# Slab fetches in long runs, and plain transposes at a layer boundary with the norm's root multiplied in later

**Profiler page.** One profiled execution on the slowest core, in us unless ns is written; L12 is line 12 of the kernel. 1 busy time (PEld: TensorE's weight loads), 2 busy tenths in 40 slices (PEclk: granted clock), 3 DMA queues, 4 the chain that ended last, 5 costly groups with the idle time before them and its releaser, 6 DMA issues.

```text
span 2232.9 us, 32874 instructions
## 1 busy us (share of the span) xinstructions
PE 2129.9 (95%) x13624; PEld 1792.4 (80%) x13624; DVE 1474.8 (66%) x1865; ACT 948.4 (42%) x1317; POOL 201.0 (9%) x385
## 2 busy tenths in 40 slices
PE   5889999999899999998999999999999999999997
PEld 3668878887798978886888888787777999988876
DVE  0445888885665788864696756667775888455654
ACT  2324655553444655545632222223246544444443
POOL 2211111110011011100010101000100011000000
PEclk9989999999999999999999999999999999999999
DMA  9989787789498687777584636454885788422254
GB/s 359 400 269 299 273 315 246 261 291 267 171 308 322 220 296 255 243 273 265 185 299 152 221 128 208 139 183 151 290 281 192 228 273 297 122 67 67 88 188 132
DMA packets 228477, 514.85 MB, mean 231 GB/s; under 512 B 36448, under 2 KB 40752, under 8 KB 225776
## 3 DMA queue, kind: packets, MB, share of 16 engines
q1 hardware_dynamic: 170320, 300.23, 40.4%
q0 software_dynamic: 54304, 202.79, 26.2%
q10 hardware_dynamic: 3712, 9.84, 1.3%
HBM read 504.37 MB, written 8.43 MB: 230 GB/s over the span
## 4 chain that ended last, share of the span: by engine, by line
PE 47%; DVE 6%; DMA 2%; ACT 2%; issue 1%; DVEq 0%; ACTq 0%
PE ps L789 14%; PE ps L790 14%; PE ps L791 14%; DVE ada_acc L2235 2%; PE ps L1455 1%; DVE wl L2335 1%; DMA ada_raw<-in_ada_w 1%; DMA w_raw<-in_w_out 1%; PE ps L1192 1%; PE ps L1158 1%; PE ps L1447 1%; PE ps L1438 1%; PE ps L845 0%; DMA w_raw<-in_pool_out 0%; ACT wh L1612 0%
## 5 line engine op out<-in xcount | busy, mean ns | idle before, releaser
L2342 DVE TENSOR_TENSOR wl<-w_raw,wh 128x1024 fp32r<-128x1024 f32 x280 | 335.2, 1222 | 237.2 <-ACT wh L1559 236.3
L1559 ACT ACTIVATE wh<-w_raw 128x1024 fp32r<-128x1024 f32 x280 | 291.1, 1056 | 381.6 <-PE ps L791 266.9
L1612 ACT ACTIVATE wh<-w_raw 128x1024 fp32r<-128x1024 f32 x220 | 230.9, 1058 | 420.4 <-PE ps L791 361.2
L789 PE MATMUL ps<-hh,wh 128*128 128x256 f32 x1280 | 372.9, 291 | 10.4 <-DVE hl L2389 7.5
L2335 DVE TENSOR_TENSOR wl<-w_raw,wh 128x1024 fp32r<-128x1024 f32 x220 | 266.7, 1221 | 173.1 <-ACT wh L1612 172.6
L790 PE MATMUL ps<-hh,wl 128*128 128x256 f32 x1280 | 362.6, 283 | 0.0
L791 PE MATMUL ps<-hl,wh 128*128 128x256 f32 x1280 | 362.1, 283 | 0.0
L2235 DVE SCALAR_TENSOR_TENSOR ada_acc<-ada_raw,cpad,ada_acc 128x1024 f32<-128x1024 f32 x264 | 330.9, 1280 | 16.9 <-DMA ada_raw<-in_ada_w 14.9
L789 PEld LDWEIGHTS ps<-hh,wh 128*128 128x128 f32 x1280 | 244.0, 191 | 37.5 <-issue 25.0
L789 PE MATMUL ps<-wh,act_hl 128*128 128x512 f32 x640 | 256.2, 400 | 1.9 <-DVE wl L2335 1.8
L790 PE MATMUL ps<-wh,act_hl 128*128 128x512 f32 x640 | 253.3, 396 | 0.0
(11 more groups left out here) (395 smaller groups left out, 3270.3 us busy)
## 6 DMA issues: line engine op xcount, KB each, us to landing
ada_raw<-in_ada_w POOLq DMA_DIRECT2D x272, 512.0 KB, 5.3
w_raw<-in_w_in SPq DMA_DIRECT2D x208, 512.0 KB, 5.7
w_raw<-in_pool_in SPq DMA_DIRECT2D x72, 512.0 KB, 4.6
w_raw<-in_w_out SPq DMA_DIRECT2D x64, 512.0 KB, 7.0
w_raw<-in_mla_in SPq DMA_DIRECT2D x56, 512.0 KB, 5.0
ada_fourth<-in_ada_w POOLq DMA_DIRECT2D x48, 512.0 KB, 6.4
w_raw<-in_pool_out SPq DMA_DIRECT2D x48, 512.0 KB, 5.3
w_raw<-in_mla_out SPq DMA_DIRECT2D x32, 512.0 KB, 4.0
```

Source lines behind the costliest of these rows:

```text
L789: pe.matmul(dst, ah, bh, start=start, stop=False, skip_group_check=True)
L1559: act.activation(wh[:, g % RING, :], w_raw[:, g % RING, :], ACT.Copy).then_inc(w_hi, 1)
L1612: act.activation(wh[:, r, :], w_raw[:, r, :], ACT.Copy).then_inc(w_hi, 1)
L2342: dve.tensor_tensor(wl[:, g % RING, :], w_raw[:, g % RING, :], wh[:, g % RING, :].bitcast(F32), ALU.subtract).then_inc(w_lo, 1)
```

**Old kernel.**

- median of 3 runs: 2231.46 us (2228.85 to 2237.37)
- profiled execution, its time: 2234.48 us
- profiled execution, its span: 2232.9 us
- TensorE busy: 2129.9 us (95%)
- VectorE busy: 1474.8 us (66%)
- ScalarE busy: 948.4 us (42%)
- mean granted TensorE clock: 0.985
- slab transfers: 32 of 96 KB

**Computes.**

```python
for l in range(DEPTH):                      # DEPTH = 2
    mod = c_act @ w_ada[l] + b_ada[l]
    shift, scale, gate = jnp.split(mod, 3, axis=-1)
    h = _rmsnorm(x, norm_g[l]) * (1.0 + scale[:, None, :]) + shift[:, None, :]
    z = h @ w_in[l]                         # 13 pieces of 512 columns
    ...                                     # Fourier, attention (rel_bias), retention, convolution
    y = jnp.concatenate([o_fft, o_na, o_ret, o_cv], axis=-1) @ w_out[l]
    x = x + gate[:, None, :] * y
# _rmsnorm: x * rsqrt(mean(x * x) + EPS) * g
```

**Change tried.** The slab is fetched by four transfers per layer instead of 16, each of four heads and with contiguous runs of 219 numbers, and the bias is read from it with overlapping rows. The reload of x for the residual comes in four parts instead of one, and the context in two instead of one. In the Fourier steps VectorE's modulation work stands behind that of the mixers. At the boundary, x is transposed with the plain identity in a new order of PSUM banks; the reciprocal root, on its diagonal, is turned into a row on all partitions by a matmul with ones, ScalarE copies it, and VectorE multiplies it in together with the scale; the shift is added by ScalarE and VectorE in the split.

```diff
-SLAB_SLOTS = ({g: 2 for g in range(20, 28)}, {g: 1 for g in range(116, 132)})
+SLAB_SLOTS = ({20: 2, 24: 2}, {116: 2, 120: 2})
+SLAB_RUN = 5 * TAB_C + GRID_W
+EDGE_BANKS = (0, 1, 4, 5, 6, 7, 2, 3)
-ADA_AHEAD = range(8, SMALL_STEP)
+ADA_AHEAD = [t for t in range(8, SMALL_STEP) if t < FFT0 or (t - FFT0) % 2]
...
-            def slab_load(l, h, par):
+            def slab_load(l, half, par):
+                h = 4 * half
...
-                              [[1, GRID_W], [TAB_C, 6], [1, GRID_W]])
-                sp.dma_start(slab_v[par * GRID_W:(par + 1) * GRID_W, h], src).then_inc(slab_in, 16)
+                              [[1, GRID_W], [TAB_R * TAB_C, 4], [1, SLAB_RUN]])
+                sp.dma_start(slab_v[par * GRID_W:(par + 1) * GRID_W, h:h + 4, :], src).then_inc(slab_in, 16)
...
-                        pool.dma_start(x4[:, TT:AT, :], ctx_v).then_inc(b_in, 16)
+                    if l and q in (CTX_AT_, CTX_AT_ + 4):
+                        n = (q - CTX_AT_) // 4
+                        if n:
+                            pool.wait_ge(b_in, 16)
+                        a = slice(n * D // 2, (n + 1) * D // 2)
+                        pool.dma_start(x4[:, TT:AT, a], ctx_v[:, :, a]).then_inc(b_in, 16)
...
-                    for t in range(TT):
-                        pe.wait_ge(xn_ok, 2 + t)
-                        for n in range(8):
-                            for kk in range(2):
+                    pe.wait_ge(res_ok, 3)
+                    for n in range(8):
+                        if n == 6:
+                            pe.wait_ge(xn_ok, 3)
+                            pe.matmul(ps[:, EDGE_BANKS[7], 0:SEQ], ones[:, :], turn_d, start=True, stop=True
+                                      ).then_inc(xn_ok, 1)
+                        if n == 7:
+                            pe.wait_ge(xn_ok, 5)
+                        for kk in range(2):
+                            for t in range(TT):
                                 k = 2 * n + kk
-                                mm = pe.matmul(ps[:, n, kk * SEQ + t * P:kk * SEQ + (t + 1) * P],
-                                               x2[:, t, k * P:(k + 1) * P], turn_d[:, t * P:(t + 1) * P],
-                                               start=True, stop=True)
-                            if t == TT - 1:
-                                mm.then_inc(xT_ps, 1)
+                                mm = pe.matmul(ps[:, EDGE_BANKS[n], kk * SEQ + t * P:kk * SEQ + (t + 1) * P],
+                                               x2[:, t, k * P:(k + 1) * P], ident, start=True, stop=True)
+                        mm.then_inc(xT_ps, 1)
...
-                                pe.wait_ge(ht_ok, l * 8 + 4)
+                                pe.wait_ge(ht_ok, l * 8 + 2)
+                        if l and p == 1 and s == 0:
+                            pe.wait_ge(ht_ok, l * 8 + 8)
...
+                    act.wait_ge(xn_ok, 4)
+                    act.activation(folded, ps[:, EDGE_BANKS[7], 0:SEQ], ACT.Copy).then_inc(xn_ok, 1)
...
+                            ins = act.activation(hh[:, k, :], ht[:, n % 2, kk * SEQ:(kk + 1) * SEQ], ACT.Identity,
+                                                 bias=mod[:, 0, k:k + 1])
...
+                def x_again(q):
+                    a = slice(q * GRP, (q + 1) * GRP)
+                    if q:
+                        act.wait_ge(x_back, l * 64 + 16 * q)
+                    act.dma_start(x2[:, :, a], (x_save if l else x).rearrange("(t p) n -> p t n", p=P)[:, :, a]
+                                  ).then_inc(x_back, 16)
...
-                        act.dma_start(x2, (x_save if l else x).rearrange("(t p) n -> p t n", p=P)).then_inc(x_back, 16)
+                        x_again(0)
...
+                    if t in (OUT_STEP + 2, OUT_STEP + 4, OUT_STEP + 6):
+                        x_again((t - OUT_STEP) // 2)
...
+                        ins = dve.scalar_tensor_tensor(dst, src, mod[:, 0, 16 + k:17 + k], folded, ALU.mult, ALU.mult)
...
+                        ins = dve.scalar_tensor_tensor(hl[:, k, :], ht[:, n % 2, kk * SEQ:(kk + 1) * SEQ],
+                                                       mod[:, 0, k:k + 1], hh[:, k, :].bitcast(F32), ALU.add,
+                                                       ALU.subtract)
```

More of the change, by code:

```diff
@@ L442, in program @@
         u, yc = o[:, 0:4, :], o[:, 12:16, :]
-        slab_v = slab[:, :].rearrange("p (h e c) -> p h e c", h=HEADS, e=6)
+        slab_v = slab[:, 0:HEADS * SLAB_RUN].rearrange("p (h n) -> p h n", h=HEADS)
         norm_t = sp_[:, 0, 0:SEQ]
@@ L1139, in turn_lat @@
                 if n == 0:
-                    pe.wait_ge(xn_ok, DEPTH + 2)
+                    pe.wait_ge(xn_ok, DEPTH + 4)
                     pe.wait_ge(b_ht, 8)
@@ L1174, in turn_new_lat @@
                 if n == 0:
-                    pe.wait_ge(xn_ok, DEPTH + 3)
+                    pe.wait_ge(xn_ok, DEPTH + 5)
                     pe.wait_ge(p_y, 6)
@@ L1579, in squares_c @@
             def squares_c(q):
-                if q == 0:
-                    act.wait_ge(b_in, 16)
-                else:
+                act.wait_ge(b_in, 16 * (q // 2) + 16)
+                if q:
                     act.wait_ge(b_ssq, q)
@@ L1635, in h_his @@
                     act.wait_ge(ht_ok, l * 8 + n + 1)
+                    if 0 < l < DEPTH:
+                        for kk in range(2):
+                            k = 2 * n + kk
+                            ins = act.activation(hh[:, k, :], ht[:, n % 2, kk * SEQ:(kk + 1) * SEQ], ACT.Identity,
+                                                 bias=mod[:, 0, k:k + 1])
+                        ins.then_inc(h_hi, 1)
+                        continue
                     a = act_hl[:, 2 * n * SEQ:(2 * n + 2) * SEQ] if l >= DEPTH else hh[:, 2 * n:2 * n + 2, :].rearrange(
@@ L1867, in _ @@
                     his(0, base + SLOTS_A, (l + 1) * STEPS, (0, 1, 2))
-                    act.wait_ge(res_ok, l * 4 + 4)
             hi(POOL0)
@@ L2287, in residual @@
                 dve.wait_ge(row_ps if q % 2 else row_ok, 32 * l + 16 * (q // 2) + 16)
-                if q == 0:
-                    dve.wait_ge(x_back, l * 16 + 16)
+                dve.wait_ge(x_back, l * 64 + 16 * q + 16)
                 y = bank(2 * (q % 2), 2).rearrange("p (t n) -> p t n", t=TT)
@@ L2307, in last_of_first_layer @@
                 dve.wait_ge(res_ok, 3)
+                dve.wait_ge(x_back, 64)
                 g_ = gt[:, :].rearrange("p (t n) -> p t n", t=TT)
@@ L2365, in ht_of @@
                 dve.wait_ge(xT_ps, l * 8 + (n + 1 if l else 8))
+                if n == 0 and 0 < l < DEPTH:
+                    dve.wait_ge(xn_ok, 5)
                 for kk in range(2):
@@ L2372, in ht_of @@
                     elif l:
-                        src = ps[:, n, kk * SEQ:(kk + 1) * SEQ]
+                        src = ps[:, EDGE_BANKS[n], kk * SEQ:(kk + 1) * SEQ]
                     elif n < 4:
@@ L2377, in ht_of @@
                         src = xT_up[:, (k - 8) * SEQ:(k - 7) * SEQ]
-                    ins = dve.tensor_scalar(ht[:, n % 2, kk * SEQ:(kk + 1) * SEQ], src, mod[:, 0, 16 + k:17 + k],
-                                            mod[:, 0, k:k + 1], ALU.mult, ALU.add)
+                    dst = ht[:, n % 2, kk * SEQ:(kk + 1) * SEQ]
+                    if 0 < l < DEPTH:
+                        ins = dve.scalar_tensor_tensor(dst, src, mod[:, 0, 16 + k:17 + k], folded, ALU.mult, ALU.mult)
+                    else:
+                        ins = dve.tensor_scalar(dst, src, mod[:, 0, 16 + k:17 + k], mod[:, 0, k:k + 1], ALU.mult,
+                                                ALU.add)
                 ins.then_inc(ht_ok, 1)
@@ L2384, in hl_of @@
                 dve.wait_ge(h_hi, l * 8 + n + 1)
+                if 0 < l < DEPTH:
+                    for kk in range(2):
+                        k = 2 * n + kk
+                        ins = dve.scalar_tensor_tensor(hl[:, k, :], ht[:, n % 2, kk * SEQ:(kk + 1) * SEQ],
+                                                       mod[:, 0, k:k + 1], hh[:, k, :].bitcast(F32), ALU.add,
+                                                       ALU.subtract)
+                    ins.then_inc(h_lo, 1)
+                    return
                 a = hh[:, 2 * n:2 * n + 2, :].rearrange("p k t -> p (k t)")
@@ L2488, in mixers_first @@
                             dve.wait_ge(tab_in, 16)
-                            dve.wait_ge(slab_in, l * 256 + 256)
-                        sl_ = slab_v[:, j, :, ::-1]
+                            dve.wait_ge(slab_in, l * 64 + 64)
+                        sl_ = bass.AP(slab[:, :].tensor, j * SLAB_RUN + GRID_W - 1,
+                                      [[HEADS * 6 * GRID_W, P], [TAB_C, 6], [-1, GRID_W]])
                         link_l(dve.tensor_tensor(bm[:, :].rearrange("p (e c) -> p e c", e=6), sl_,
@@ L3094, in _ @@
             link(dve.reciprocal(st[:, 16:16 + TT], st[:, 12:12 + TT]))
-            dve.wait_ge(x_back, 16 * DEPTH + 16)
```

(1 more changed line is left out.)

**Effect.** Change in run time: -1.2%.

The changed kernel takes 2205.3 us as the median of four executions (2202.2 to 2210.62), against 2233.01 us of the kernel before: a ratio of 0.9878, 95% interval 0.985 to 0.9906. That is 27.7 us less, and 2.7 us under the range of the prediction. The profiled execution took 2202.2 us.

What follows compares the result with a forecast made beforehand. TensorE, busy 95% of the span, was taken to set the time. Savings of 5.3 + 4 + 3 + 3 = 15.3 us, taken as 13 for returning modulation-weight waits, gave 2218 us, range 2208 to 2228.

Steps and rivals of the forecast that it cites:

- The waits for split weights: TensorE's waits for split weights, 12.5 us in all: save 4 of 5.0 late in layer 0, some 3 of the other 7.5.
- The discount: Some of the 15.3 us summed savings returns as waits for modulation weights, which stream at their own pace; 13 taken.
- The boundary's start: Between layers 0 and 1, layer 1's first product moves from 605.64 to about 600.3 us: 5.3 us saved.
- The transposes that need only three quarters of x: At the boundary, 24 passes needing the first three column groups take 7.1 us, from about 589.1 to near 596.2.
- what follows them up to the first product: At the boundary: 1 us for root row and copy, 2 for two pairs of scaled blocks, 1 for the first residue.
- VectorE's extra work hides behind the first piece: At layer 1's start, about 0.3 us extra per pair stays hidden, as the first piece's slots take TensorE longer.
- The order of the modulation work: In the Fourier steps, modulation work behind the mixers saves 3 of the 6.4 us of waits behind the Fourier copies.
- x and the context in parts: Together with fewer, longer slab transfers, saves 4 of 5 us late in layer 0 and some 3 of the other 7.5.
- The feared late landing of one of x's four fetches: Strongest way to the other side: one fetch landing late at each residual holds the output steps, for 2245 us.

**Why the prediction was right in direction and missed the size.**

The main cause of the 27.7 us is that the bias slab is no longer fetched in rows of 256 bytes. With the short rows and their sixteen transfers per layer put back and all else kept, the kernel took 2218.03 us, a ratio of 0.9939 instead of 0.9878: 13.6 of some 27 us. With long runs but sixteen transfers per layer it stayed at 0.9874, so the number of transfers does not matter. The long runs also carry 0.7 MB less per layer, by estimate 2 us at 312 GB/s, and no run kept the bytes and changed the rows alone. But between 155 and 165 us, with about the same bytes of the slab in flight (some 0.5 MB before, 0.45 MB after), the DMA engines moved 2.23 MB before and 3.12 MB after, and they were full in both.

**The waits for split weights were sized wrong, and the rest of what the slab cost was put at nothing.** The prediction took the 12.5 us that TensorE waited for weight residues as all that the slab and the parts of x and the context could give, and 7 of it as the gain. Undone, the slab's rows cost 13.6 us and the parts of x and the context 2.9, together 16.5. In layer 0 alone the short rows cost 11 us before the first attention score (191.4 against 180.5 us). TensorE's waits between 130 and 200 us in the kernel before show why that stayed unseen:

```profile
PE ps L845 <- DMA ada_fourth<-in_ada_w: 3.6, 2, 2.2
PE ps L789 <- DVE wl L2342: 2.7, 2, 2.0
PE ps L845 <- DMA ada_raw<-in_ada_w: 1.5, 2, 1.2
```

Only 2.7 of 7.8 us stand under the residues; 5.1 stand under modulation weights, which another queue fetches through the same DMA engines. In the changed kernel 0.6 us are left in that window. Under which name the time stands is not fixed: with the short rows alone put back, 5.8 of 8.5 us in this window stood under the residues, and over the whole span the residue waits rose from 4.4 to 12.6 us. That is 8.2 us, so the sign was there in the row that the prediction read, but not all of the cost. Around the gaps the granted clock also fell, to 0.83 and 0.84 over two stretches of 10 us (1.00 is TensorE's higher level, 2.4 GHz, and 0.50 its lower, 1.2 GHz), and that slowing is in no row of waits. With the short rows put back, TensorE's own busy time was 4.8 us longer. The windows of the kernel before showed both: in these 70 us TensorE was busy for 62.2, at a mean granted clock of 0.92, and started 451 instructions; in the changed kernel it started 547.

The Trainium skill's page "DMA: Bandwidth & Descriptors", section "Specifications", gives 512 bytes as the least size of a transfer for the line rate. The trace agrees: 223 GB/s with the 256-byte rows in flight, 312 with the 876-byte runs, at a DMA share of 0.99 and 1.07.

**The discount was wrong in sign.** The prediction took 2 us off because modulation weights "stream at their own pace". TensorE's waits for them in the layers fell instead, from 11.3 us (6.8 and 4.5 over the whole span) to 2.2. In the kernels with one part undone or added they were 2.0 to 5.1 us, so no single part brings them back, and why they fell so far stays open.

**The boundary's start came out by two errors that cancel, and what it is worth was missed.** The first product of layer 1 was forecast 5.3 us earlier and came 5.4 us earlier: 11.6 us behind the reduction of the squares at the end of layer 0, instead of 17.0. In part that is luck. The transposes that need only three quarters of x were put at 7.1 us and took 5.5; what follows them up to the first product was put at 4 us and took 5.75 (572.36 to 578.11). What failed is a term that the prediction put at nothing: behind a wait of 3.54 us the first products ran at a granted clock of 0.50 and then 0.82, and the 96 products of the first four weight slots (512 KB of weights each) took 14.0 us instead of 11.4. So at the fifth slot 2.8 us were left, and 3.9 by the last attention scores.

The prediction also said that VectorE's extra work hides behind the first piece, the first 512 columns of layer 1's input product. In the changed kernel it does: a pair of blocks came every 1.70 us instead of 1.63, and TensorE waited for no residue there. It would not hide behind a faster TensorE, as VectorE splits all eight pairs before it makes the residue of the fifth weight slot. With the last transposes repeated so that the gap before the first product was filled, the clock stayed at 1.00, but TensorE then stood 1.53 us at the fifth slot and began it only 0.8 us earlier; the kernel took 2207.35 us and was no faster. With the old boundary in the changed kernel it took 2211.76 us, 4.5 us more by the ratio. The Trainium skill's page "TensorE: Matmul & The Clock Gate", section "HAM oscillation — how this bites in real kernels", tells of products that start at the lower clock behind a wait; this trace agrees, with 0.50 behind a wait of 3.54 us.

**The order of the modulation work was sized about right, by a balance that was not forecast.** Forecast were 3 of the 6.4 us that TensorE waited behind the Fourier copies. All of them left the list, but in the layer-0 stretch that held 5.7 of them, waits of 4.4 us took their place elsewhere. With the old order back the kernel took 2208.77 us, 3.6 us more by the ratio, and the 5.7 us came back.

**x and the context in parts gave a little, and not in layer 0.** They were forecast with the slab, mostly in layer 0's output steps. With both whole again the kernel took 2209.81 us, 2.9 us more by the ratio, and it lost them in the stretch with layer 1's output steps (397.7 against 394.2 us); layer 0's kept its time. Which of the two gave it was not separated. The feared late landing of one of x's four fetches did not show.

Undone one at a time, the four parts cost 13.6, 4.5, 2.9 and 3.6 us, 24.6 of about 27. Only the first is clear of the intervals by itself; the kernel with the gap filled, which gained nothing, also lies 3.6 us above the changed one by the ratio. The other three rest on the stretch of the trace in which each appears. That stretch at the boundary also varies: 188.0 to 191.9 us in the kernels with the new boundary, 192.6 and 195.2 in the two with the old.

**What to carry to other kernels.**

Count what a badly shaped transfer costs over its stretch, with instructions done, granted clock and GB/s, and not by the one wait that names its queue: with the DMA engines full, part of the wait here stood under the name of another queue's weights, and part under none. Read overlapping rows from one long run in place of fetching each row. An earlier start of TensorE is worth less where a new wait ahead of it lowers the clock, and filling that wait gains only what the next engine's order of work lets through; so look for what that engine makes between the first slots and the ring's next one.

**What the runs showed of the hardware.**

- Slab transfers of 96 KB in 256-byte rows landed in 9.2 us, of 219 KB in 876-byte runs in 7.9, of 54.8 KB in such runs in 7.0 (medians).
- With DMA engines full (shares of 0.99 and 1.07) and about 0.5 MB of the slab among the packets of 10 us, all queues together moved 223 GB/s beside 256-byte rows and 312 beside 876-byte runs.
- The plain transposes took 5.52 us for 48 passes (115 ns each; the trace has two for each transpose), at a clock of 1.00, and TensorE had not stood before them; the scaled ones took 9.47 us for 64 (148 ns) behind a wait of 4.77 us, and 10.17 us behind one of 4.62.
- The clock can fall once or twice for nearly the same gaps: waits of 4.77 and 2.28 us slowed only the transposes in one trace, and waits of 4.62 and 2.28 us slowed the first products as well (0.82 to 0.84) in another.
- Behind a wait of 3.54 us the first 96 products of layer 1 took 14.0 us, with 0.50 and 0.82 granted in the first two stretches of 5 us; with the wait cut to 0.86 us by repeated transposes the clock stood at 1.00 there.
